# First norm, u projection, S5 operators and S5 recurrence of a hybrid layer in one block, with the turned tokens kept in a ring in SBUF

## What was changed

The first three parts and the recurrence become one block, with one loop over steps t on each engine. PE turns tile t, then runs the projections that `projected(t)` names: a group of three tiles is projected over the three steps after it is complete, as 3, 3 and 2 of the 8 weight blocks, 6 groups in all, 48 projections of 384 (the last group 256) columns. Their operand is `ring`, two buffers of three turned tiles in SBUF, and `hblk` is gone; the write to `hT_d` stays, since the retention reads it. ACT evicts both halves of a turned tile, after it has squared the next tile. DVE evicts no turned half; it makes the powers, `Bb` and `Bq` after tile 1, `Bp` in the steps of `W_AT` and `Cop` in those of `C_AT`. The projections rotate through four PSUM banks where there were two, and `Bp`'s transposes have one pair where there were two. The `wblk` loads are issued at the kernel's start, behind two memsets. `Kop` is cleared in halves and evicted between the first and the second state input. `cst_t` takes `gnw_t`'s place, and `gnw_t` is loaded in the GLU block as its last table.

```diff
+        def turned(t):
+            return ring[t // 3 % 2][:, t % 3]
+
+        def projected(step):
+
+            g, r = divmod(step - 3, 3)
+            return [(g, ct) for ct in ((0, 1, 2), (3, 4, 5), (6, 7))[r]] if 0 <= g < 6 else []
...
+        W_AT = [2, 4, 6, 8, 10, 12, 14, 16]
+        C_AT = [9, 11, 13, 15, 17, 18, 19, 20]
...
+            if t >= 2:
+                v.wait_ge(n["tp"], 2 * (t - 1))
             v.scalar_tensor_tensor(out=hbt, in0=x_t, scalar=small[:, 2:3], in1=gam_ap,
                                    op0=ALU.mult, op1=ALU.mult).then_inc(n["hb"], 1)
...
-                for t in range(NT):
-                    b = t % 2
-                    if t >= 2:
-                        sp.wait_ge(n1["hb"], t - 1)
-                    sp.dma_start(out=xa[b][:], in_=xs[t]).then_inc(s_xa[b], 16)
-                    if t >= 1:
-                        sp.wait_ge(n1["ev0"], t)
-                        sp.wait_ge(n1["ev1"], t)
-                        sp.dma_start(out=hT_d[t - 1], in_=hTt[1 - b][:]).then_inc(s_hst[1 - b], 16)
...
+                for t in range(NT + 1):
+                    if t + 2 < NT:
+                        sp.wait_ge(n1["hb"], t + 1)
+                        sp.dma_start(out=xa[t % 2][:], in_=xs[t + 2]).then_inc(s_xa[t % 2], 16)
+                    if t:
+                        sp.wait_ge(n1["ev"], 2 * t)
+                        sp.dma_start(out=hT_d[t - 1], in_=turned(t - 1)).then_inc(s_hst[(t - 1) % 6], 16)
+                sp.wait_ge(n1["hb"], NT)
+                sp.dma_start(out=s5i_t[:], in_=s5i).then_inc(s_s5i, 16)
...
+                g.memset(Bp[:], 0.0).then_inc(s_zero, 1)
+                g.memset(Bq[:], 0.0).then_inc(s_zero, 1)
+                for ct in range(8):
+                    g.dma_start(out=wblk[ct][:], in_=w_in[:, ct * 128:(ct + 1) * 128].rearrange(
+                        "(k p) c -> p k c", p=128)).then_inc(s_wblk[ct], 16)
+                g.wait_ge(s_Bq, 1)
+                g.memset(Cop[:, 0:16], 0.0).then_inc(s_zero, 1)
+                g.wait_ge(n1["hb"], NT)
+                for ct in range(4, 8):
+                    g.memset(Cop[:, ct * 4:ct * 4 + 4], 0.0).then_inc(s_zero, 1)
+                for h in range(2):
+                    g.wait_ge(s_u, NU - 4 + 4 * h)
+                    g.memset(Kop[:, 4 * h:4 * h + 4], 0.0).then_inc(s_kz, 1)
...
+                for t in range(21):
+                    if t < NT:
+                        turn(t)
+                    for g, ct in projected(t):
+                        project(g, ct)
+
+                    if t - 1 in W_AT:
+                        c = W_AT.index(t - 1)
+                        pe.wait_ge(s_Bp, c + 1)
+                        if c:
+                            pe.wait_ge(s_wev, 2 * c)
+                        for r in range(2):
+                            pt = ps[4 + r][:].bitcast(BF16)
+                            for i in range(8):
+                                ins = pe.transpose(pt[:, i * 128:(i + 1) * 128],
+                                                   Bp[:, i, r].rearrange("p q c -> p (q c)"), ident[:])
+                            ins.then_inc(s_wt, 1)
...
+                for t in range(22):
+                    if t < NT:
+                        a.wait_ge(s_xa[t % 2], 16 * (t // 2 + 1))
+                        norm_act_head(a, t, xa[t % 2][:], hb[t % 2][:], n1)
+                    if 0 < t <= NT:
+                        turned_out(t - 1)
+                    u_out(t - 1)
+                    if t - 2 in W_AT:
+                        ct = W_AT.index(t - 2)
+                        for r in range(2):
+                            a.wait_ge(s_wt, 2 * ct + r + 1)
+                            a.activation(out=Wop[:, ct, :, r, :],
+                                         in_=ps[4 + r][:].bitcast(BF16).rearrange("p (n s) -> p n s", n=8),
+                                         func=AF.Copy).then_inc(s_wev, 1)
...
-                for t in range(NT):
-                    b = t % 2
-                    if t >= 2:
-                        v.wait_ge(s_hst[b], 16 * (t // 2))
-                    norm_dve_scale(v, t, xa[b][:], hb[b][:], gam[:], n1)
-                    norm_dve_evict(v, t, hTt[b], n1)
...
-                for n in range(NBLK):
-                    nt = min(4, NT - n * 4)
-                    if n >= 2:
-                        sp.wait_ge(s_u, 8 * (n - 1))
-                    sp.dma_start(out=hblk[n % 2][:, 0:nt],
-                                 in_=hT_d[n * 4:n * 4 + nt].rearrange("t p k c -> p t k c")).then_inc(s_hblk[n % 2], 16)
...
+                for t in range(22):
+                    if t < NT:
+                        norm_dve_scale(v, t, xa[t % 2][:], hb[t % 2][:], gam[:], n1)
+                    if t == 1:
+                        coefficients()
+                    for g, ct in projected(t - 1):
+                        if ct % 2:
+                            v.wait_ge(s_u, g * 8 + ct + 1)
+                            o, x = u_view(g, ct)
+                            v.tensor_copy(out=o, in_=x).then_inc(s_uev[1], 1)
+                    if t in W_AT:
+                        state_in_op(W_AT.index(t))
+                    if t in C_AT:
+                        state_out_op(C_AT.index(t))
...
+                sp.dma_start(out=gnw_t[:], in_=gnw).then_inc(s_tab, 16)
```

More of the change, by code:

```diff
@@ L85, in build @@
         ident = keep("ident", [128, 128], BF16)
-        gnw_t = keep("gnw_t", [128, 1024])
         small = keep("small", [128, 16])
@@ L140, in build @@
-        s_cdve, s_cact = sem("coef_dve"), sem("coef_act")
-        n1 = {k: sem("n1_" + k) for k in ("sq", "ms", "sqrt", "rec", "hb", "tp", "ev0", "ev1")}
-        s_ident = sem("ident_cast")
+        room["at"] = 0
+        uT = sb("uT", [128, 8, 8, NCH], BF16)
+        Wop = sb("Wop", [128, 8, 8, 2, 128], BF16)
+        Cop = sb("Cop", [128, 32, 9, 2, 32], BF16)
+        mark1 = room["at"]
+        wblk = [sb("wblk%d" % i, [128, 16, 128], BF16) for i in range(8)]
+        LPr = sb("LPr", [128, 32, 9])
@@ new lines, in gelu @@
+                def gelu(cp):
+                    for x in range(2):
+                        ct = cp * 2 + x
+                        for b, (t0, t1) in enumerate(TS):
+                            n = ct * 3 + b
+                            a.wait_ge(s_yd, n + 1)
+                            a.activation(out=yS[:, ct, t0:t1, :].rearrange("p t c -> p (t c)"),
+                                         in_=ysb[n % 2][:, 0:(t1 - t0) * 144], func=AF.Gelu_apprx_tanh).then_inc(s_gl, 1)
+                evict(0, 0)
@@ new lines, in _ @@
+                for ct in range(8):
+                    a.wait_ge(s_k, ct + 1)
+                    a.wait_ge(s_kz, ct // 4 + 1)
+                    for q in range(4):
+                        ins = a.activation(out=Kop[q * 32:(q + 1) * 32, ct, :, q * 32:(q + 1) * 32],
+                                           in_=ps[4 + ct % 2][q * 32:(q + 1) * 32, 0:256].rearrange("p (n c) -> p n c", n=8),
+                                           func=AF.Copy)
+                    ins.then_inc(s_kev, 1)
@@ L234, in _ @@
+                evict(0, 1)
+                for cp in range(4):
+                    if cp < 3:
+                        evict(cp + 1, 0)
+                        evict(cp + 1, 1)
+                    gelu(cp)
             @block.vector
```

546 lines of the change are left out of this document (240 added, 306 removed).

## The program it belongs to

```python
h = rms_norm(x, norm_mix)
u, q, k, v, g = split(h @ w_in)            # u: 1024 columns
# S5: lam_bar, b_bar from lam, log_step, b; a complex diagonal state of 64 in 64 groups of 16 channels
bu = einsum('nlgh,gph->lngp', ug, b_bar)
xs = associative_scan(a, bu)               # over positions
y = gelu(einsum(xs, c).real + d * u)
y = y * sigmoid(y @ w_glu + b_glu)
# retention over q, k, v, g; then
x = x + concat(y, ret) @ w_out
x = x + (silu(gate) * up) @ w_ffn_out      # gate, up from rms_norm(x) @ w_ffn_in
```

## The kernel as it stood

| | us |
|---|---|
| median of 3 runs | 2364.29 |
| lowest and highest run | 2338.98, 2488.21 |
| profiled execution, its own time | 2317.58 |
| its span, slowest core (core 3) | 2316.0 |
| spans of the 8 cores | 2294.0 to 2316.0 |
| PE, DVE, ACT, POOL busy | 1865.6, 917.3, 433.2, 278.3 |

### Profiler output for the unedited kernel

How to read it: one execution, slowest core, us unless ns; L and a number is a source line. 1 busy time by engine, 2 the same in 40 slices (tenths; PEclk the granted TensorE clock), 3 DMA queues, 4 the chain that set the end, 5 groups by cost and what they waited for, 6 DMA issues and landing times.

```text
span 2316.0 us, 32387 instructions; the slowest of 8 cores (2294.0 to 2316.0 us)
## 1 busy us (share of the span) xinstructions
PE 1865.6 (81%) x11872; PEld 1006.7 (43%) x11872; DVE 917.3 (40%) x1719; ACT 433.2 (19%) x1043; POOL 278.3 (12%) x262
## 2 busy tenths in 40 slices
PE   1216962322898989888699999999999999999998
PEld 1112441211444444434245556546545645655653
DVE  3344757888335464635125141131131131122117
ACT  3320222111333232324014100000000000000014
POOL 0013010000214040403110101101101101100100
PEclk9999985556999999999799999999999999999999
DMA  5559100002993929291882668519619638644804
GB/s 161 186 164 162 59 6 10 1 1 40 187 180 86 208 72 232 67 217 41 206 134 41 77 92 88 57 30 116 60 14 128 62 30 109 64 47 69 88 9 164
DMA packets 290089, 218.06 MB, mean 94 GB/s; under 512 B 204272, under 2 KB 254832, under 8 KB 286224
## 3 DMA queue, kind: packets, MB, share of 16 engines
q0 software_dynamic: 242176, 100.67, 37.1%
q1 hardware_dynamic: 47760, 115.33, 15.7%
HBM read 288.83 MB, written 27.82 MB: 137 GB/s over the span
## 4 chain that ended last, share of the span: by engine, by line
PE 59%; DMA 4%; DVE 3%; ACT 3%; issue 2%; POOL 1%; DVEq 0%; SPq 0%; ACTq 0%; POOLq 0%
PE ps L1338 30%; PE ps L1351 15%; PE ps L967 5%; PE ps L1315 5%; DMA hTc<-hT_d 3%; PE ps L982 3%; ACT ro L1140 1%; DMA xn<-xs 1%; DVE rB L1176 1%; POOL vm L949 1%; DVE yb L1216 1%; DVE bst L1204 0%; ACT kx L1118 0%; PE ps L1035 0%; DVE rA L1175 0%
## 5 line engine op out<-in xcount | busy, mean ns | idle before, releaser
L1338 PE MATMUL ps<-mixT,wgu 128*128 128x384 bf16 x4224 | 687.7, 326 | 1.5 <-ACT mixT L186 1.3
L1338 PEld LDWEIGHTS ps<-mixT,wgu 128*128 128x128 bf16 x4224 | 413.1, 98 | 275.1 <-issue 1.8
L1351 PE MATMUL ps<-w,actT 128*128 128x512 bf16 x1584 | 342.8, 379 | 9.5 <-DVE actT L1392 9.5
L1392 DVE TENSOR_TENSOR actT<-sil,ps 128x384 bf16<-128x384 f32 x132 | 73.1, 554 | 610.9 <-ACT sil L1433 610.9
L1361 DVE TENSOR_TENSOR xn<-xn,ps 128x512 f32<-128x512 f32 x252 | 171.6, 687 | 274.7 <-PE ps L1351 176.8
L967 PE MATMUL ps<-wkv,hTc 128*128 128x512 bf16 x1088 | 257.3, 392 | 17.4 <-DMA hTc<-hT_d 15.1
L1351 PEld LDWEIGHTS ps<-w,actT 128*128 128x128 bf16 x1584 | 154.6, 98 | 197.1 <-issue 11.6
L1433 ACT ACTIVATE sil<-ps 128x384 f32<-128x384 f32 x132 | 64.8, 491 | 901.2 <-PE ps L1338 901.2
L1295 POOL DMA_DIRECT2D wgu<-w_f x88 | 100.5, 1148 | 633.5 <-PE ps L1338 555.9
L967 PEld LDWEIGHTS ps<-wkv,hTc 128*128 128x128 bf16 x1088 | 107.5, 101 | 143.3 <-issue 35.0
L353 PE MATMUL ps<-hblk,wblk 128*128 128x512 bf16 (+1 forms) x640 | 124.1, 354 | 42.2 <-DMA wblk<-w_in 33.6
(11 more groups left out here) (205 smaller groups left out, 1534.7 us busy)
## 6 DMA issues: line engine op xcount, KB each, us to landing
wgu<-w_f POOLq DMA_DIRECT2D x88, 512.0 KB, 8.4
hTc<-hT_d SPq DMA_DIRECT2D x68, 512.0 KB, 7.0
w<-w_f POOLq DMA_DIRECT2D x11, 2048.0 KB, 17.1
xa<-xs SPq DMA_DIRECT2D x17, 1024.0 KB, 7.1
xn<-xs SPq DMA_DIRECT2D x3, 3072.0 KB, 37.8
y<-yo SPq DMA_DIRECT2D x18, 512.0 KB, 2.7
hT_d<-hTt SPq DMA_DIRECT2D x17, 512.0 KB, 3.2
hblk<-hT_d SPq DMA_DIRECT2D x4, 2048.0 KB, 11.7
```

What stands on the lines that cost most here:

```text
L1338: ins = pe.matmul(ps[pb + x][:, 0:cn], wgu[fc % 3][:, k, x, :], h2T[:, k, c0:c0 + cn], start=(k == 0), stop=(k == 15))
L1351: ins = pe.matmul(ps[4 + cb][:], actT[k][:, ri * 128:(ri + 1) * 128], w2[:, k, cb * 512:(cb + 1) * 512], start=(k == 0), stop=(k == G - 1))
L1392: v.tensor_tensor(out=actT[fi][:, c0:c0 + cn], in0=sil[n % 2][:], in1=ps[(n % 2) * 2 + 1][:, 0:cn], op=ALU.mult).then_inc(s_act, 1)
```

## Timing with the edit

New time over old: 0.9353, so faster.

| | before | changed |
|---|---|---|
| median of 3 runs, us | 2364.29 | 2193.25 |
| lowest run, us | 2338.98 | 2187.60 |
| span of the profiled execution, us | 2316.0 | 2186.1 |
| ratio, 95% interval | | 0.9353, 0.9282 to 0.9425 |
| ratio measured again on another chip | | 0.9413, 0.9389 to 0.9437 |

The change is faster, by about 6%: 136 us of 2325 by the second ratio. The ratios leave out executions in which a die ran at a lower clock; the high medians of some runs come from those. The forecast was 2205 us.

The account below looks back on a forecast made before the run. The first 584 us were a row of stages with different limits and little overlap. Recurrence start 355.7 - 214 = 142 gained, 2 given back, so 2317.6 becomes 2178, or 2205 as the median; range 2165 to 2265.

Parts of the forecast that it names:

- Z: Time at which DVE starts the recurrence, the one time the change can move: from 355.7 to 214 us.
- Start-up: Kernel's start to the first projection: first tile's scaling at 21.98, first projection at 52.5 us.
- Weights, 5 us (0 to 20): Allowance for the projection's weights: first blocks there in time, the last landing at 55 to 75, near when wanted.
- rival 2: Start-up loads share full DMA engines: tiles take 15.4, late weights cost 15 more; 2208 by the profile, chance 0.10.
- PE's sum, 140.7: PE's work from the first projection: 104.3 for 384-column projections, 14.2 for 256-column ones, 22.2 for transposes.
- Handovers, 15 (6 to 49): PE's waits for a scaled tile or an operator: 0.7 us for each of 21.
- DVE beside PE: DVE's work over the projection steps sums to 186; from step 9 a step is 9.5 against PE's 9.4.
- Kop hidden: Kop's stretch of 335.5 to 355.6 is hidden behind DVE's recurrence; without that cover it would cost up to 20.
- gnw_t, 2 us (0 to 7): Loading gnw_t as the last table, ahead of ACT's retention work, gives back 2 us.
- The rule on the clock: Skill's rule that idle gaps between matmul bursts halve PE's clock; the sum has too little idle time, 0.7 of 9.4.
- Rival 1: PE runs at the lower clock throughout the projections: 275 us of work, 2297 by the profile, chance 0.10.
- rival 3: The ring does not overlap, so a step is the sum, about 30 us: 2449 by the profile, slower, chance 0.04.

Follow-up runs that it names:

- the two kernels without them: Changed kernel with six of eight weight blocks loaded, and with four blocks of 256 columns instead of eight of 128: recurrence starts at 210.8 and 209.1 us.
- wide blocks: Changed kernel with the projection's weights loaded as four blocks of 256 columns instead of eight of 128, same bytes: ratio 0.9400 (0.9383 to 0.9418).

## Afterwards

### Why the prediction was right, and which of its steps were not

- **What bounds, and Z as the one number.** Right. On core 3 Z fell by 137.1 us and the span by 132.1; as means over the cores 133.7 and 134.9. The predicted gain in Z was 142. That the span followed Z so closely is in part luck: as means in the first execution the recurrence took 1.5 us more and the stretch 3.1 more, and what follows ACT's first retention work 7 less (1678 against 1685), for which the prediction has no term and the runs no cause.
- **Start-up.** First projection 51.05, forecast 52.5. Fits; the first scaling was at 20.53, 1.5 earlier than taken.
- **Weights, 5 us (0 to 20).** Too small: PE waited 11.3 us, in the step where the last two blocks were first wanted. The median landing was 44.1 us, with the tiles at 11.7 beside them. So rival 2 held in part, for the first 85 us: its late weights, priced at 15, cost 9 to 11 us of Z by the two kernels without them, and its tiles of 15.4 did not come. The term names the right load, "the last, issued when the first have landed": it was issued at 23.71, but landed at 85 and not at 55 to 75.
- **PE's sum, 140.7.** Measured 143.0 in the window. 16 products of 384 columns in 2.6 us, as written. With idle time ahead they were longer: 4.38 after 10.12 us without work, where another group took 2.76 after 1.19; 9.17 for 48 after 2.91, and 9.62 after 6.65, where 7.96 is usual.
- **Handovers, 15 (6 to 49).** Too large: PE's waits for `hb` are 8.3 us from 60 to 205, with 1.9 for an eviction at the end. They are not 0.7 at each tile; they are 2.6 to 2.9 at each step with two projections, where DVE's step is the longer one.
- **DVE beside PE.** The step from 9 on, forecast as 9.5 on DVE against 9.4 on PE, was 9.6 as a mean on DVE, and PE's own at most 8.85. So DVE set these steps, and PE's waits for `hb`, inside the term for handovers, are the difference. The step that failed is that Z was taken as PE's end: PE's last product ends at 215.6, forecast 213, and DVE's last `Cop` build and eviction end 4.7 later. The tail behind the last tile, one `Bp` and four `Cop` builds, had no term in the sum.
- **Sizes together.** -1.5 start, +6.3 weights, +2.3 products, -4.8 waits, +4.7 DVE's tail are +7 over 213, 6.3 over the 214 taken; measured 220.3.
- **Kop hidden.** Right, shown by the kernel that uncovers it. "Up to 20" without cover was too much: 8.5 of DVE's waiting, 10.8 of the time.
- **The recurrence, 228 us.** 230.4 from Z to the last eviction of y as a mean, 228.9 before: 1.5 longer, not explained. That it became longer is one of the prediction's own signs of being wrong, by this small amount.
- **gnw_t, 2 us (0 to 7), retention no more than 3 us later.** The place was right, the cause wrong. The stretch grew by 3.1 as a mean in the first execution and by 6.9 in the second, by 9.4 on core 7, and with `gnw_t` out of the way by 3.1. It is `wkv` that lands late. The prediction bounded this by a tile's load and not by the GLU's own loads with full engines, though the earlier trace rows shows the share 1.04 there.
- **The median.** 2193 against 2205. The offset of the median from the profiled execution, taken as 27 from three runs that reached 2488, was 5.7 (2193.25 against 2187.60). The sum's 2178 was 9.6 too low. That the two errors cancel to 12 is luck.
- **The rule on the clock.** The Trainium skill (TensorE: Matmul & The Clock Gate, "Why this matters for your kernels") warns of idle gaps between bursts. The trace agrees in kind, and little in amount: the granted clock is 0.95 from 51 to 220 (0.83 from 60 to 90, where PE waited for weights, and 1.00 there with wide blocks), and the three longer groups above cost 1.2 to 1.7 us each. Rival 1 would have needed products 0.325 apart. They were 0.162 in the median, and PE was at work 86% of the time from 60 to 205 (125.41 of 145.0).
- **The ring (rival 3).** A step of 9.1 to 10.1 us leaves nothing of it: the sum of all waits would have been 30. The forecast steps of 9 to 10 us held from tile 9 on and not from tile 6: tile 7 is scaled 23.8 us behind tile 6 (72.71 and 96.50), in the wait for weights.

### What to carry to other kernels

When stages with different limits are put into one, sum each engine over the whole and then ask who has work left when the last tile is through: that tail is on the path, and builds moved into it count in full (48 us for eight). An operator fits a gap only if its single buffer is free there, and gains that fill the same idle time do not add. Loads moved to the start are paid by the first tiles beside them, so here fewer and wider loads came first; and a gain ahead of a stretch in which all cores load may not reach the end, so measure the end as well as the stage.

### What was unexpected of the hardware

Weight loads written as rows of 512 B instead of 256 B, same bytes, took away an 11.3 us wait of PE and moved the stage's end by 10 to 11 us, about as much as loading a quarter less did (9 to 10). With eight loads the last was held back until the first had landed, 11.00 us; with six narrow or four wide ones none was, and which of the two differences counts was not parted. And the eight cores, which exchange nothing, did not have the same time for the same loads: 35.7 to 45.2 us for one stretch in one execution, with 216 GB/s on one core and 192 on another, and not in a fixed order of who came first.
